# Fetched expert rows: scaled and added by VectorE between weight splits, in place of GpSimd

**Trace summary.** One profiled execution on the slowest core, in us unless ns is written; L12 is line 12 of the kernel. 1 busy time (PEld: TensorE's weight loads), 2 busy tenths in 40 slices (PEclk: granted clock), 3 DMA queues, 4 the chain that ended last, 5 costly groups with the idle time before them and its releaser, 6 DMA issues.

```text
span 1497.4 us, 19737 instructions
## 1 busy us (share of the span) xinstructions
PE 1457.7 (97%) x7271; PEld 1196.0 (80%) x7271; DVE 1171.8 (78%) x1002; ACT 954.0 (64%) x881; POOL 104.0 (7%) x108
## 2 busy tenths in 40 slices
PE   8999999999999999999999999999999999999996
PEld 6867789998776688888888888888888888888774
DVE  5757465554645788888888889888888888889997
ACT  4645444443344377787787787777778778777663
POOL 2013300000012110000000000000000000000620
PEclk9999999999989999999999999999999999999998
DMA  9651067945622689999999999999999999999970
GB/s 330 183 148 57 29 194 261 344 173 197 151 75 85 227 326 385 370 394 379 374 383 396 361 377 395 373 370 396 371 368 397 374 364 396 380 375 384 391 278 29
DMA packets 206897, 443.18 MB, mean 296 GB/s; under 512 B 10720, under 2 KB 42496, under 8 KB 206848
## 3 DMA queue, kind: packets, MB, share of 16 engines
q1 hardware_dynamic: 197296, 423.85, 78.3%
q10 hardware_dynamic: 8400, 14.48, 2.7%
q0 software_dynamic: 1152, 4.19, 0.7%
HBM read 426.76 MB, written 15.73 MB: 296 GB/s over the span
## 4 chain that ended last, share of the span: by engine, by line
PE 93%; DVE 4%; ACT 1%; issue 1%; DMA 1%; DVEq 0%; ACTq 0%
PE bank L1002 28%; PE bank L1004 27%; PE bank L1003 27%; PE bank L1217 2%; PE bank L1019 2%; PE bank L1248 2%; PE bank L1445 2%; DVE wl L1940 1%; PE bank L1031 1%; DVE wl L1486 1%; DMA ring<-in_w_in_a_dram 0%; PE bank L1398 0%; PE bank L1212 0%; DVE h L1777 0%; DMA h<-in_x_dram 0%
## 5 line engine op out<-in xcount | busy, mean ns | idle before, releaser
L1002 PE MATMUL bank<-wh,arena_r 128*128 128x512 f32 x1432 | 564.8, 394 | 4.9 <-DVE wl L1940 4.8
L1940 DVE TENSOR_TENSOR wl<-ring,wh 128x2048 fp32r<-128x2048 f32 x221 | 513.8, 2332 | 69.6 <-ACT wh L939 69.6
L1004 PE MATMUL bank<-wl,arena_r 128*128 128x512 f32 x1432 | 558.6, 390 | 0.0
L1003 PE MATMUL bank<-wh,arena_r 128*128 128x512 f32 x1432 | 558.0, 390 | 0.0
L939 ACT ACTIVATE wh<-ring 128x2048 fp32r<-128x2048 f32 x221 | 423.2, 1918 | 94.9 <-PE bank L1004 94.8
L1002 PEld LDWEIGHTS bank<-wh,arena_r 128*128 128x128 f32 x1432 | 269.0, 188 | 63.9 <-DVE wl L1940 10.1
L1004 PEld LDWEIGHTS bank<-wl,arena_r 128*128 128x128 f32 x1432 | 268.9, 188 | 57.0
L1003 PEld LDWEIGHTS bank<-wh,arena_r 128*128 128x128 f32 x1432 | 269.1, 188 | 53.8
L1486 DVE TENSOR_TENSOR wl<-ring,wh 128x2048 fp32r<-128x2048 f32 (+1 forms) x64 | 144.5, 2264 | 94.1 <-ACT wh L721 93.9
L721 ACT ACTIVATE wh<-ring 128x2048 fp32r<-128x2048 f32 (+1 forms) x64 | 120.7, 1892 | 111.6 <-PE bank L1004 106.9
L1940 DVE TENSOR_TENSOR wl<-arena,wh 128x2048 fp32r<-128x2048 f32 x64 | 146.5, 2292 | 20.2 <-ACT wh L939 20.2
(11 more groups left out here) (265 smaller groups left out, 1279.0 us busy)
## 6 DMA issues: line engine op xcount, KB each, us to landing
ring<-in_moe_w_in_dram SPq DMA_DIRECT2D x168, 1024.0 KB
ring<-in_moe_w_out_dram SPq DMA_DIRECT2D x56, 1024.0 KB
arena<-in_moe_w_out_dram SPq DMA_DIRECT2D x40, 1024.0 KB, 8.8
slot<-in_moe_w_in_dram SPq DMA_DIRECT2D x32, 1024.0 KB, 8.9
arena<-in_moe_w_in_dram SPq DMA_DIRECT2D x24, 1024.0 KB, 7.5
ring<-in_dense_w_in_dram SPq DMA_DIRECT2D x22, 1024.0 KB
slot<-in_moe_w_out_dram SPq DMA_DIRECT2D x16, 1024.0 KB, 7.2
ring<-in_dense_w_out_dram SPq DMA_DIRECT2D x11, 1024.0 KB
```

The costliest lines, as they stand in the source:

```text
L1002: pe.matmul(out_, lh, rh, start=start, stop=False, skip_group_check=True)
L1003: pe.matmul(out_, ll, rh, start=False, stop=False, skip_group_check=True)
L1004: return pe.matmul(out_, lh, rl, start=False, stop=stop, skip_group_check=True)
L1940: dve.tensor_tensor(wl[:, n % SPLITS, :], slot_at[SLOT[k % PER_EXPERT]], wh[:, n % SPLITS, :].bitcast(F32), ALU.subtract).then_inc(split, 1)
```

**Old kernel.**

| | us |
|---|---|
| median of three runs | 1497.49 |
| profiled execution | 1499.15 |
| span of its trace | 1497.4 |
| PE busy | 1457.7 (97%) |
| DVE (VectorE) busy | 1171.8 (78%) |
| ACT (ScalarE) busy | 954.0 (64%) |
| POOL (GpSimd) busy | 104.0 (7%) |

**Reference program.**

```python
def moe_swiglu(h, w_router, w_in, w_out):
    ...
    xb = xt[buf_tok].reshape(n_blk, MOE_BLOCK, d)
    def expert_block(args):
        xblk, e = args
        g, u = jnp.split(xblk @ w_in[e], 2, axis=-1)
        return (jax.nn.silu(g) * u) @ w_out[e]
    yb = lax.map(expert_block, (xb, blk_e)).reshape(cap, d)
    yb = (yb.astype(jnp.float32) * buf_w[:, None]).astype(h.dtype)
    out = jnp.zeros((n_tok, d), h.dtype).at[buf_tok].add(yb)
    return out.reshape(bsz, seq, d)
    ...
    h = layer_norm(ALPHA * h + ffn, ln_g[l, 1], ln_b[l, 1])
```

**Patch.** GpSimd keeps the fetches and loses its four multiplications and four additions. VectorE does each multiplication and addition as one operation on half a row block (128 x 512), eight in all, four ahead of the splits of units 26 to 29 of the last turn and four ahead of those of units 36 to 39. The second block's fetches wait for VectorE's count.

```diff
+for _n in range(8):
+    EXPERT_WORK.setdefault((26, 36)[_n // 4] + _n % 4, []).append(("sum", _n))
...
                 for k in range(2):
                     if tt:
-                        pool.wait_ge(summed_rows, k + 1)
+                        pool.wait_ge(summed_rows, 2 * k + 2)
                     pool.indirect_dma_start(h[:, k, :], None, xb[:, :],
                                             bass.IndirectOffsetOnAxis(ap=there_i[:, k, tt, :], axis=0)).then_inc(found, 16)
-                pool.wait_ge(found, 32 * (tt + 1))
-                for k in range(2):
-                    pool.tensor_scalar(h[:, k, :], h[:, k, :], there_g[:, k, tt, :], None, ALU.mult).then_inc(added, 1)
-                    pool.wait_ge(added, 4 * tt + 2 * k + 1)
-                    pool.tensor_tensor(pre[:, tt, :], pre[:, tt, :], h[:, k, :], ALU.add).then_inc(added, 1)
-                    pool.wait_ge(added, 4 * tt + 2 * k + 2)
-                    pool.sem_inc(summed_rows, 1)
...
+                        elif what == "sum" and last:
+                            tt, nth, half = f // 4, f // 2 % 2, f % 2
+                            cols = slice(512 * half, 512 * half + 512)
+                            dve.wait_ge(found, 32 * tt + 32)
+                            if f == 0:
+                                dve.wait_ge(e_added, 1)
+                            if nth:
+                                dve.wait_ge(summed_rows, 4 * tt + half + 1)
+                            dve.scalar_tensor_tensor(out=pre[:, tt, cols], in0=h[:, nth, cols], scalar=there_g[:, nth, tt, :],
+                                                     in1=pre[:, tt, cols], op0=ALU.mult, op1=ALU.add).then_inc(summed_rows, 1)
...
             for tt in range(NT):
-                dve.wait_ge(summed_rows, 2 * tt + 2)
+                dve.wait_ge(summed_rows, 4 * tt + 4)
                 add_last(tt)
```

More of the change, by code:

```diff
@@ L370, in decoder_kernel @@
         summed_rows = sem("summed_rows")
-        added = sem("added")
         rows_stored = sem("rows_stored")
```

**After the run.** The kernel needs nearly the same time, 0.4% less.

With the change the kernel takes 1492.65 us (median of 7 runs, 1490.83 to 1492.93), against 1498.74 us (1497.39 to 1499.18) for the kernel before in the runs beside it: 6.1 us less, ratio 0.996 with a 95% interval of 0.995 to 0.997.

What follows compares the result with a forecast made beforehand. In the last turn TensorE sets the pace, fed by ScalarE rounding and VectorE splitting. Sum: 1497.5 - 6.8 (lost pace back) + 1.0 (added operations) = 1491.7 us, 8 in 10 between 1489.8 and 1494.0.

Steps and rivals of the forecast that it cites:

- Lost pace: Last turn, TensorE: stretches 3.8 and 3.0 us too long while GpSimd works on fetched rows; some 6.8 us should return.
- Its reason: Last turn: VectorE stands still under GpSimd's additions; two splits take 6.70 us, not 2 x 2.29, beside 3.09 us adding.
- What is added: Eight VectorE operations, two groups of four units: 5.7 us together, mostly absorbed, charged 0.5 us a group, 1.0 in all.
- a reserve: VectorE's splits in the last turn: 0.43 us to spare per unit; with three units in flight, some 1 us in hand.
- The fetches: GpSimd's fetches of rows in the last turn: no wait for them was expected.
- Its rival: Stretched splits come from something that stays, such as fetches: nothing returns, all 5.7 us shows, 1503.2 us; slower by over 0.2%: 0.03.

**Why the prediction was right, and where it was not exact.**

The main cause of the 6.1 us: GpSimd's arithmetic on the fetched rows held up VectorE's weight splits (the subtractions that give the low part of a weight unit, 2.29 us each when undisturbed), and TensorE, which was waiting for them, lost 6.7 us in the last turn. With the arithmetic left out and the fetches kept the kernel took 1493.07 us, 5.5 us less than the 1498.59 of the kernel before beside it, and no split was stretched. None of the gain comes from GpSimd being done sooner: its last instruction ended 67 us before the kernel did.

- Lost pace. The forecast took 6.8 us to come back. It read them from the distances between transpositions on TensorE, which come after a known number of weight units. From the first transposition of the last turn to the same later one, behind the disturbed stretch, it was 74.41 us before and 67.71 with the arithmetic left out, so 6.7 us. Reading the loss from the distance between equal marks of TensorE, and not from the 27.8 us that GpSimd was busy (16.1 multiplying, 11.7 adding), gave the size.
- Its reason. The forecast laid all of it to GpSimd's four additions. This step was too simple. Without the additions next to nothing is lost: with the multiplications kept alone it is 0.1 us. But additions alone (rows added unscaled) lose 3.9 us, and both together 6.7. Two additions in a row alternate with the splits (four splits of 3.29 to 4.50 us), and in the first block of tokens the second falls partly on operations of VectorE that take an input from PSUM and were not held. With a multiplication between them, a split started 0.25 to 0.84 us after each of the four additions (four splits of 4.42 to 4.49 us in the trace of before). One multiplication besides lay over the building of the two masks, which took 1.33 us there and 0.48 without it, and one beside a split of 2.60 us. By these durations multiplications and additions together hold VectorE up 3.3 us longer than the additions alone: 2.15 us in the four splits, 0.85 in the masks, 0.3 in the one split. How the 2.8 us more that TensorE loses divide between them was not tried. The size came out although the reason was too simple, because the distances also hold what the multiplications add.
- The rule behind it. Under "Who interferes with whom" the Trainium skill's page "SBUF — State Buffer" says that a VectorE instruction with two SBUF inputs contends with a GpSimd instruction that reads SBUF, and that the loser of the shared pair blocks fully. The traces agree for the additions: a split of 2.29 us takes 4.42 to 4.49 us when an addition has begun before it in the kernel before, and ends some 2.15 us after the addition does. For the multiplications, which read one tensor, they agree one way only. A multiplication that began while a split ran was held (4.66 us, where the shortest of all runs took 2.85), but a split that began after a multiplication and overlapped it for 2.4 us lost only 0.6, and the measurement decides.
- What is added. The forecast charged 1.0 us for the eight operations given to VectorE; they cost 0.5 us in the first group of four, next to nothing in the second. The term was of the right kind, twice too large. It rested on a reserve: VectorE's waits for ScalarE ahead of the splits, and the units in flight. The reserve is there and is limited: with eight more operations the kernel took 1498.24 us and had lost 5.6 us, so the second eight cost 5.1 of the 8 x 0.66 = 5.3 us that they occupy (the forecast had taken 0.71 us for each).
- The fetches. The forecast expected no wait for them; VectorE has no idle time ahead of any of the eight operations. Its rival, that the fetches stretch the splits, is excluded by the kernel with the fetches alone, where no split lasts over 2.295 us.

The forecast's sum was 1497.5 - 6.8 + 1.0 = 1491.7 us, a fall of 5.8; measured, 1498.74 - 1492.65 = 6.1 against the runs beside it, in the trace 6.7 - 0.5 = 6.2.

**What to carry to other kernels.**

An engine at 7% busy, whose work ends 67 us before the kernel does, can still slow the whole kernel, by making another engine's instructions longer: look for instructions of one shape with two durations (2.29 and 4.49 us here), and for what ran beside the long ones. Moving that work to the engine it disturbs paid here because that engine had reserve between its deadlines: eight operations of 0.66 us were hidden but for 0.5 us, and the next eight cost nearly their full length.

**What the runs showed of the hardware that was not expected.**

GpSimd's two instructions of one pair are far from equal as neighbours of VectorE's splits: four multiplications of 128 x 1024 cost TensorE 0.1 us, four additions 3.9, and the eight together 6.7. The two are of much the same length (at least 2.85 and 2.58 us).

GpSimd's instruction for an indirect fetch took 0.93 to 2.97 us in the run with fetches alone, but up to 4.95 us in the changed kernel and up to 7.15 us with the eight more operations, where VectorE ran operation after operation without a gap; in the same stretches another took only 2.74 and 2.75. No unit waited for it here; whether VectorE holds it up was not tried apart.
